# A decoder step on one core: output transposes moved behind the sums, clearings on GpSimd, one weight piece loaded earlier

## The diff under test

On TensorE and VectorE the output transposes and their evacuation change places in a step: on TensorE behind the sums instead of ahead of them, on VectorE behind both masks instead of between them. The clearing of `pn`, `pm1` and `pm2` goes from VectorE to GpSimd, and both readers wait for all four increments. Weight piece 1 of `w_attn_out` is loaded after the projection's end instead of with the other pieces behind the sample's caches.

```diff
@@ vector, attention
                 def attend(q):
-                    for x in score_at.get(q, ())[0:1]:
+                    for x in score_at.get(q, ()):
                         mask_and_max(x)
                     if q in turn_o_at:
                         o_move(turn_o_at[q])
-                    for x in score_at.get(q, ())[1:2]:
-                        mask_and_max(x)
                     if q in turn_p_at:
                         pT_evac(turn_p_at[q][1])
@@ tensor, attention
                     for x in score_at.get(q, ()):
                         scores(x)
+                    for x in sum_at.get(q, ()):
+                        sums(x)
                     if q in turn_o_at:
                         transposes(turn_o_at[q], 2)
-                    for x in sum_at.get(q, ()):
-                        sums(x)
                     if q in turn_kd_at:
                         transposes(turn_kd_at[q], 3)
@@ sync, tile(k), after the projection
                 load_v(2)
                 load_vn(1)
+                load_wb(1)
@@ sync, main
             for i in range(6):
-                load_wb(i)
+                if i != 1:
+                    load_wb(i)
@@ gpsimd
     def gpsimd(pool):
+        over.recurrence_over(pool)
+        nc.gpsimd.memset(pn[:, :, :, :], 0.0).then_inc(cleared, 1)
+        nc.gpsimd.memset(pm1[:, :, :, :], 0.0).then_inc(cleared, 1)
+        nc.gpsimd.memset(pm2[:, :, :, :], 0.0).then_inc(cleared, 1)
         over.attention_over(pool)
@@ scalar, place_p; vector, place
-            act.wait_ge(cleared, 3)
+            act.wait_ge(cleared, 4)
...
-            dve.wait_ge(cleared, 3)
+            dve.wait_ge(cleared, 4)
@@ vector, clear
             over.recurrence_over(dve)
-            V.memset(pn[:, :, :, :], 0.0).then_inc(cleared, 1)
-            V.memset(pm1[:, :, :, :], 0.0).then_inc(cleared, 1)
-            V.memset(pm2[:, :, :, :], 0.0).then_inc(cleared, 1)
             V.memset(gss[NS:P, NT * GH:], 1.0).then_inc(cleared, 1)
```

## The computation

```python
def dilated_window_attn_prompt(q, k, v, window, dilation):
    ...
    qb = to_residue_blocks(q)
    kk = with_prev_block(to_residue_blocks(k))
    vv = with_prev_block(to_residue_blocks(v))
    s = jnp.einsum('bnqhd,bnkhd->bnhqk', qb, kk).astype(jnp.float32)
    ...
    s = jnp.where(mask[None, :, None], s, -jnp.inf)
    m = jnp.max(s, axis=-1, keepdims=True)
    p = jnp.exp(s - m)
    den = jnp.sum(p, axis=-1, keepdims=True)
    o = jnp.einsum('bnhqk,bnkhd->bnqhd', p / den, vv.astype(jnp.float32))
    lse = (m + jnp.log(den))[..., 0]

def merge_out(x, o_attn, az, o_gla, gz, mg_a, mg_b, gla_norm_w, w_attn_out, w_gla_out, w_out):
    ...
    ya = jnp.einsum('bsc,cd->bsd', o_attn.astype(x.dtype) * jax.nn.silu(az), w_attn_out)
    yb = jnp.einsum('bsc,cd->bsd', o_gla * jax.nn.silu(gz), w_gla_out)
    mixed = jax.nn.sigmoid(mg_a) * ya + jax.nn.sigmoid(mg_b) * yb
    return x + jnp.einsum('bsd,de->bse', mixed, w_out)
```

## Baseline

| | |
|---|---|
| median of 3 runs (2366.71 to 2373.11) | 2366.73 us |
| the profiled execution's own time, and its span | 2376.85 us, 2375.1 us |
| TensorE busy, span | 2276.9 us, 96% |
| VectorE, ScalarE, GpSimd busy, span | 71%, 34%, 13% |
| TensorE, VectorE, ScalarE busy in 1720 to 1800 us (80 us of attention) | 75.70, 67.26, 56.99 us |
| the same in 1882 to 1897 us (15 us, end of attention) | 6.30, 12.02, 7.00 us |
| DMA in 1950 to 1960 us | share 1.04, 397 GB/s |
| output transposes waiting for the copied output `c_oT` in attention | 2.5 us, 2 times |
| the three clearings on VectorE (`pn`, `pm1`, `pm2`) | 138, 1018, 1978 ns |
| one mask with its maximum on VectorE, mean | 360 ns |

### Its profile

The page is one execution under the profiler, slowest core; times in us unless marked ns, Lnnn a source line. Parts: engine busy times, 40 slices in busy tenths (PEclk is TensorE's granted clock), DMA queues, the critical chain, the costliest instruction groups (busy, mean ns, idle before and its releaser), DMA issues. The chain is left out here.

```text
span 2375.1 us, 36222 instructions
## 1 busy us (share of the span) xinstructions
PE 2276.9 (96%) x12996; PEld 1835.6 (77%) x12996; DVE 1696.5 (71%) x3309; ACT 806.0 (34%) x1705; POOL 300.9 (13%) x491
## 2 busy tenths in 40 slices
PE   7999999889999999999999999889999898999998
PEld 5788778767788888888878887668788646888887
DVE  6756567757785688888877876887888758556663
ACT  5332221112224432211212232767767524122121
POOL 1000012212110011222212220112111000000000
PEclk8999999999999999999999999999999999999999
DMA  8999999999997567888787888767465497434431
GB/s 264 239 283 324 284 280 281 240 243 280 291 270 228 189 178 252 256 270 262 248 245 226 278 270 305 258 209 229 161 200 182 135 325 289 180 126 160 169 143 65
DMA packets 271184, 553.40 MB, mean 233 GB/s; under 512 B 33392, under 2 KB 60480, under 8 KB 268896
## 3 DMA queue, kind: packets, MB, share of 16 engines
q1 hardware_dynamic: 200688, 358.77, 44.5%
q0 software_dynamic: 58000, 166.36, 27.1%
q10 hardware_dynamic: 12320, 25.96, 2.9%
HBM read 442.60 MB, written 191.50 MB: 267 GB/s over the span
## 5 line engine op out<-in xcount | busy, mean ns | idle before, releaser
L1675 PE MATMUL b_acc<-b_whi,a_hi 128*128 128x512 f32 x1792 | 707.6, 395 | 20.2 <-DVE b_wlo L1338 13.6
L1677 PE MATMUL b_acc<-b_whi,a_lo 128*128 128x512 f32 x1792 | 701.7, 392 | 0.0
L1676 PE MATMUL b_acc<-b_wlo,a_hi 128*128 128x512 f32 x1792 | 701.4, 391 | 0.0
L1675 PEld LDWEIGHTS b_acc<-b_whi,a_hi 128*128 128x128 f32 x1792 | 339.0, 189 | 93.6 <-issue 16.0
L1088 ACT CAST b_whi<-b_w 128x2048 fp32r<-128x2048 f32 (+1 forms) x127 | 228.7, 1802 | 531.1 <-PE b_acc L1677 349.7
L1677 PEld LDWEIGHTS b_acc<-b_whi,a_lo 128*128 128x128 f32 x1792 | 338.3, 189 | 71.3
L1676 PEld LDWEIGHTS b_acc<-b_wlo,a_hi 128*128 128x128 f32 x1792 | 339.1, 189 | 68.4
L1338 DVE TENSOR_TENSOR b_wlo<-b_w,b_whi 128x2048 fp32r<-128x2048 f32 (+1 forms) x127 | 273.1, 2151 | 88.0 <-ACT b_whi L1088 88.0
L1132 ACT ACTIVATE c_sm<-c_sm,c_ends 128x256 f32<-128x256 f32 (+1 forms) x384 | 172.5, 454 | 8.5 <-DVE c_ends L1486 8.3
L1486 DVE CUSTOM_DVE_ANT_0 c_sm<-c_p_s,c_mask 128x256 f32<-128x256 f32 (+1 forms) x384 | 120.3, 360 | 36.7 <-PE c_p_s L1764 34.8
L991 POOL DMA_DIRECT2D a_x<-tm x188 | 107.4, 580 | 249.8 <-DVE sT L1452 174.7
(11 more groups left out here) (374 smaller groups left out, 3486.8 us busy)
## 6 DMA issues: line engine op xcount, KB each, us to landing
b_w<-t SPq DMA_DIRECT2D x64, 1024.0 KB, 8.4
t<-in_w_in POOLq DMA_DIRECT2D x48, 1024.0 KB, 11.5
b_w<-in_w_in SPq DMA_DIRECT2D x47, 1024.0 KB, 8.1
a_x<-tm POOLq DMA_DIRECT2D x167, 256.0 KB, 7.1
tm<-b_st SPq DMA_DIRECT2D x128, 256.0 KB, 7.5
b_ck<-in_cache_kv_w POOLq DMA_DIRECT2D x96, 256.0 KB, 5.2
c_qk<-tm SPq DMA_DIRECT2D x96, 256.0 KB, 3.5
t<-t POOLq DMA_DIRECT2D x16, 1024.0 KB, 11.8
```

What stands on the lines that cost most here:

```text
L1675: nc.tensor.matmul(out, stat_hi, mov_hi, start=first, stop=False)
L1676: nc.tensor.matmul(out, stat_hi, mov_lo, start=False, stop=False)
L1677: return nc.tensor.matmul(out, stat_lo, mov_hi, start=False, stop=last)
```

## Timing with the edit

New time over old: 1.0034, so close to no change.

The changed kernel is slower, by a third of a per cent. Over 13 runs of each kernel its time is 1.0034 of the time before, with a 95% interval of 1.002 to 1.0047; 0.34% of 2367.92 us, the median of before, is 8 us. The median of the changed kernel is 2379.86 us, so the two medians lie 12 us apart; what follows goes by the ratio. The forecast was 2358.7 us, between 2349 and 2369.

A forecast was written before the change was run, and what follows sets the result against it. The prediction took TensorE to set the pace in attention (75.70 us busy of 80). Its terms, 5 + 1 - 2 + 3 + 1 = 8 us gained, gave 2358.7 us, between 2349 and 2369.

The forecast's parts named there:

- the charge for the key transposes: Attention stage: VectorE moves the output behind both masks, so key transposes needing its bank may wait; 2 us charged.
- its strongest way to a slower kernel: Attention: key transposes wait about 0.5 us in all 48 tasks, 24 us against gains of 10 to 13; slower had 0.10.
- two-block tasks hide the trip in their longer sums: Attention tasks with two blocks of keys: longer sums in between hide VectorE's later output move; part of the 2 us charge.
- The gaps between blocks of TensorE work: TensorE in attention: one issue gap of 0.17 us saved per task, 48 times, 8.2 us, of which 5 us kept.
- the shorter wait for the copied output: Attention: output transposes wait less for the evacuated output, 2.5 us in all; 1 us gained.
- The clearings: End of attention: three clearings, 3.1 us on the chain of waits, go to free GpSimd; 3 us gained.
- The early weight piece: Takes 0.5 MB out of a stretch where pieces need 14.03 us to land; 1.3 us, of which 1 us kept.

## Looking back

### Why the prediction was wrong

**The main cause of the result.** The kernel got 0.34% slower because the key transposes now wait for the output's trip through the one PSUM bank that both use. In the first 44 of 48 attention tasks, TensorE's weight loads idled 6.2 us ahead of the key transposes before the change and 29.6 us after it. After it, the key transposes began within 0.25 us of the end of VectorE's copy in 41 of 44 tasks. With the reordering alone the kernel took 1.0051 of the time before; with everything but the reordering 0.9986. With the key transposes moved two steps later, the same reordering no longer cost 15.4 us of this stretch (363.7 to 379.1) but gained 8.8 us (376.5 to 367.7).

**Both halves of the reordering lengthen the exposed part of the trip.** Putting the output transposes behind the sums takes the sums out of the time that hides the trip. With this alone the kernel took 1.0022 of the time before, and the 44 tasks 372.9 us instead of 364.0. Putting VectorE's copy behind both masks makes the trip itself longer: in one task the copy began 1.27 us after the transposes' weight loads, and the key transposes idled 0.95 us. With this alone the kernel took 1.0021, and the tasks 372.1 us. The two together took 379.1 us, but their waits don't add up: the weight loads idled 88.2 us of the stretch before, 96.6 us with VectorE's half alone, 97.0 us with TensorE's half alone, and 98.8 us with both. Once one half has exposed the trip, the other adds only about 2 us of idle time; the rest of the difference is that of the clock, below.

**The step that failed: the charge for the key transposes.** The prediction named this wait, also as its strongest way to a slower kernel (0.5 us in all 48 tasks, 24 us, 2379 us), and yet put only 2 us into its sum. Measured are 23.4 us more idle time. That the median, 2379.86 us, lies so near that other side is in part luck: its wait had another origin, and the gains that it took off and the clock that it left out were not those measured. Two readings went wrong. First, the prediction took the wait to come only from the copy's place behind the masks. In 31 of the 44 tasks VectorE was free by the time the output transposes ended, and still the copy of 0.69 us plus the handover makes 0.96 us from the end of the output's weight loads to the end of the copy, which had to fit beneath the probability transposes alone. Second, it said that two-block tasks hide the trip in their longer sums. With the sums ahead of the output transposes they hide nothing. The probability transposes cover 0.47 us in a one-block task and 0.91 us in a two-block task; the gaps left are 0.7 and 0.27 us, and 1.1 us (seven times) or 2.1 to 2.7 us (three times) where work of the recurrence and the masks delay the copy. The trace of the kernel before already held this: the copy took 0.69 us, and the weight loads of the probability transposes ahead of the keys 0.42 us in a one-block task.

**The gaps between blocks of TensorE work: right mechanism, undersized.** The prediction kept 5 us for the spared gap of 0.17 us per task and 1 us for the shorter wait for the copied output. In the changed kernel the idle time right before and behind the output transposes fell from 17.1 to 7.9 us in the 44 tasks, and between sums and probability transposes from 18.3 to 9.5 us; between scores and sums, now neighbours in this step too, it rose from 7.3 to 12.1. That is 13.2 us less. With the key transposes moved two steps later, the reordering gained 8.8 us of the stretch. The gain was real and was outweighed.

**The clock took a further part.** Idle time of TensorE's weight loads in the stretch rose by 10.6 us in sum (88.2 to 98.8); the other 4.5 of the 15.1 us are a longer busy time of the weight loads (275.73 to 280.26), of which the 9 loads more are about 0.5 us. The granted clock over it was 0.99 before and 0.97 after. This is the changed kernel, with TensorE's busy time, that of its weight loads, VectorE, ScalarE and GpSimd behind the length of each stretch, and the clock third from the end:

```profile
1596.00:1600.00 4.00, 1.48 (x11) 1.28 (x10) 3.49 (x12) 2.26 (x14) 0.00 (x0) 0.87 0.54 185
1600.00:1604.00 4.00, 4.00 (x26) 3.11 (x25) 1.84 (x10) 4.00 (x8) 1.00 (x2) 0.50 0.01 4
```

TensorE was busy for 1.48 of the first 4 us, with one wait of 2.72 us ahead of key transposes in it, and then ran 4 us at half clock, 1.2 GHz. The wait is this:

```profile
1599.37 0.71 PEld L1742 LDWEIGHTS c_p_qk<-ident,c_qk 128*128 128x128 f32 x4 [2.72 <-issue]
```

The kernel before has such a drop near 1592 us too, but none near 1690, where both kernels with the whole reordering and the keys in their old place have one. Each kernel was profiled in one execution. The page "TensorE: Matmul & The Clock Gate" of the Trainium skill says, in Part 1, "What's actually happening", that the throttled state is the default and that activity releases it; by that rule, this trace agrees. The clock isn't the main cause: with either half of the reordering alone the clock stayed at 0.99 and the stretch was still 8 to 9 us longer. That the waits brought on the further drops is argued from their place and not shown.

**The clearings: right.** The prediction gave 3 us for taking three clearings from VectorE at the end of attention. From the 44th to the last output transposes it was 34.6 us before and 30.8 us with everything but the reordering; with the reordering alone it was 33.7 us and in the changed kernel 29.5. That is some 4 us less, both times, with the clearings on GpSimd. These pairs differ in the early weight piece too, but it had landed by 1505.6 us in the changed kernel. By whole times the two together are not clear of noise (0.9986, with an interval up to 1.0). GpSimd was as fast as VectorE (2.02 us against 1.98 us for the largest).

**The early weight piece: not seen.** The prediction kept 1 us for it. From the last output transposes to the end of the span it was 484.2 and 484.4 us in the two kernels that load it late, and 482.3 to 485.7 us, 484.4 us on average, in the six that load it early. The first piece that is loaded late did land in 12.97 instead of 14.03 us, but with the reordering alone, where no piece comes early, it took 12.96 us as well, so this doesn't speak for the early piece. No run changed the weight piece alone; a gain of 1 us would be lost in the spread of 3.4 us among the six.

### What to carry to other kernels

When one buffer serves several producers in turn, the work between two of its users is what hides the trip from writer to reader to next writer. Before moving a user, add up that trip from the trace (here 0.66 us of transposes, 0.69 us of copy and the handovers, of which the one from the copy to the next transposes took 0.17 to 0.18 us) and lay beside it what will stand between, for each kind of task. Work of like shape is worth putting side by side, as the 0.17 us of each spared gap showed here, but not two users of one buffer: the reordering gained 8.8 us of 377 only once the next user stood two steps further away.

"Issue" in front of an instruction with several waits can hide a real one: look at what the operation needs, and compare its start with the end of the other engine's work (0.17 to 0.18 us behind it, task after task). The Trainium skill, page "Perfetto Trace Analysis", section "Optimization Strategy", reads the same gap repeated on a busy engine as a possible sign of too little SBUF or PSUM; by that rule, this trace agrees, with 0.26 or 0.27 us ahead of the key transposes in most two-block tasks.

### What the runs showed of the hardware

The gap of 0.17 us, which the prediction read off between transposes and sums, doesn't come with every passage between transposes and other matmuls, but with a passage between blocks that use the array in different shapes. This is the changed kernel; the first shape of each line (128*128, 64*64) is that of the array.

```profile
1717.92 0.42 PEld L1742 LDWEIGHTS c_p_qk<-ident,c_qk 128*128 128x128 f32 x4 [1.14 <-issue]
1718.51 0.43 PEld L1826 LDWEIGHTS c_p_g<-d_gv,d_kdT 64*64 64x64 f32 x16 [0.17 <-issue]
...
1721.61 0.47 PEld L1742 LDWEIGHTS c_p_qk<-ident,c_qk 128*128 128x128 f32 x4
1722.05 0.97 PEld L1843 LDWEIGHTS c_p_g<-d_gv,d_att 128*128 128x128 f32 x8
```

From transposes at 128*128 to matmuls at 64*64 the weight loads idle 0.17 us; from the same transposes to ordinary matmuls at 128*128 they don't idle at all (1721.61 plus 0.47 is 1722.08, and the next start at 1722.05). So the reordering spared one of the step's three changes of shape: before they were from the scores' 64*128 to the output transposes' 128*128, to the sums' 128*64 and back to 128*128, after it from 64*128 to 128*64 to 128*128. The Trainium skill states in "TensorEngine Tiling (Array Packing)", section "Key Properties", that "Changing tiling mode (not just tile) drains the TensorE"; by that rule, the trace agrees, with 0.12 to 0.17 us at most changes in the stretch and less at none.
